# Hybrid attention block: top-k steps, pair values and early sparse scores moved in the order of work

**Trace summary.** The page is one execution under the profiler, slowest core; times in us unless marked ns, Lnnn a source line. Parts: engine busy times, 40 slices in busy tenths (PEclk is TensorE's granted clock), DMA queues, the critical chain, the costliest instruction groups (busy, mean ns, idle before and its releaser), DMA issues.

```text
span 728.2 us, 9745 instructions
## 1 busy us (share of the span) xinstructions
PE 722.0 (99%) x3460; PEld 576.6 (79%) x3460; DVE 520.8 (72%) x754; ACT 336.8 (46%) x483; POOL 241.6 (33%) x197
## 2 busy tenths in 40 slices
PE   8999999999999999999999999999999999999998
PEld 5878878787776666788889988888888888888887
DVE  6355887899886865537656569695968778695972
ACT  6244753465567777722334353534344252535320
POOL 4005225011224653003301091815436180816610
PEclk9999999999999999999999999999999999999999
DMA  9409231311111202133190225151331505131102
GB/s 322 149 15 264 83 117 58 116 58 58 58 58 30 74 16 57 59 116 115 38 338 3 75 98 175 59 173 58 116 115 51 179 0 177 53 115 58 58 16 101
DMA packets 44037, 70.62 MB, mean 97 GB/s; under 512 B 2657, under 2 KB 27489, under 8 KB 44002
## 3 DMA queue, kind: packets, MB, share of 16 engines
q1 hardware_dynamic: 44000, 70.16, 29.5%
q10 hardware_dynamic: 2, 0.00, 0.0%
HBM read 65.71 MB, written 2.10 MB: 93 GB/s over the span
## 4 chain that ended last, share of the span: by engine, by line
PE 94%; DVE 3%; ACT 1%; POOL 1%; issue 1%; DMA 0%; DVEq 0%; ACTq 0%
PE ps L1804 8%; PE ps L1803 8%; PE ps L1802 8%; PE ps L421 7%; PE ps L423 7%; PE ps L422 7%; PE ps L1830 6%; PE ps L1832 6%; PE ps L1831 6%; PE ps L414 6%; PE ps L416 5%; PE ps L415 5%; PE ps L1684 1%; PE ps L1620 1%; PE ps L1654 1%; PE ps L1716 1%
## 5 line engine op out<-in xcount | busy, mean ns | idle before, releaser
L1802 PE MATMUL ps<-b_hi,cut_hi 128*128 128x512 f32 (+1 forms) x280 | 104.1, 372 | 0.0
L1803 PE MATMUL ps<-b_lo,cut_hi 128*128 128x512 f32 (+1 forms) x280 | 103.9, 371 | 0.0
L1804 PE MATMUL ps<-b_hi,cut_lo 128*128 128x512 f32 (+1 forms) x280 | 103.9, 371 | 0.0
L421 PE MATMUL ps<-cut_hi,a_hi 128*128 128x512 f32 x224 | 90.3, 403 | 0.0
L423 PE MATMUL ps<-cut_hi,a_lo 128*128 128x512 f32 x224 | 87.7, 392 | 0.0
L422 PE MATMUL ps<-cut_lo,a_hi 128*128 128x512 f32 x224 | 87.6, 391 | 0.0
L909 ACT ACTIVATE qo_sb<-ps 128x512 f32<-128x512 f32 x32 | 19.2, 599 | 135.7 <-PE ps L1804 91.0
L631 POOL TENSOR_TENSOR a_lo<-qo_sb,a_hi 128x512 fp32r<-128x512 f32 x49 | 78.2, 1617 | 5.6 <-ACT a_hi L919 5.6
L405 DVE TENSOR_TENSOR cut_lo<-raw,cut_hi 128x2048 fp32r<-128x2048 f32 (+2 forms) x33 | 52.1, 1579 | 27.9 <-ACT cut_hi L397 27.9
L397 ACT ACTIVATE cut_hi<-raw 128x2048 fp32r<-128x2048 f32 (+2 forms) x33 | 48.5, 1468 | 31.1 <-PE ps L416 22.7
L1803 PEld LDWEIGHTS ps<-b_lo,cut_hi 128*128 128x128 f32 x280 | 52.8, 188 | 9.1
(11 more groups left out here) (199 smaller groups left out, 1665.7 us busy)
## 6 DMA issues: line engine op xcount, KB each, us to landing
raw<-in_w_ff_dram SPq DMA_DIRECT2D x32, 1024.0 KB, 5.6
raw<-in_w_in_dram SPq DMA_DIRECT2D x16, 1024.0 KB, 5.7
gates<-in_x_dram SPq DMA_DIRECT2D x8, 512.0 KB, 5.9
raw<-in_w_out_dram SPq DMA_DIRECT2D x4, 1024.0 KB, 5.0
raw<-in_w_in_dram SPq DMA_DIRECT2D x4, 512.0 KB, 7.4
raw<-in_w_branch_sb_dram SPq DMA_DIRECT2D x2, 1024.0 KB, 5.1
raw<-in_w_branch_sa_dram SPq DMA_DIRECT2D x4, 512.0 KB, 6.2
out_dram<-gates SPq DMA_DIRECT2D x7, 256.0 KB, 2.0
```

Of the source, the lines that this page charges most:

```text
L421: nc.tensor.matmul(dst, l_hi, w_hi, start=start, stop=False)
L1802: T.matmul(dst, w_hi[:, w], b_hi[:, k, a:b], start=(k == 0), stop=False)
L1803: T.matmul(dst, w_hi[:, w], b_lo[:, k, a:b], start=False, stop=False)
L1804: mm = T.matmul(dst, w_lo[:, w], b_hi[:, k, a:b], start=False, stop=(k == KD - 1))
```

**Timings so far.**

| | us |
|---|---|
| median of 3 (730.05 to 730.27) | 730.05 |
| the profiled execution's time | 729.97 |
| its span | 728.2 |
| PE busy | 722.0 (99%) |
| DVE busy | 520.8 (72%) |
| ACT busy | 336.8 (46%) |
| a top-k step over 256 / 384 / 512 columns, start to start | 0.98 / 1.25 / 1.52 |
| DVE idle before each of the four scalings of the QSA heads | 1.28 |
| DVE idle before the last cut of VSB weights, 132.15 us | 1.52 |
| gate matmul, start to start | 0.23 |
| PE, last gate matmul before a sparse turn to the second one after it, no scores between (227.75 to 228.32) | 0.57 |
| the same with a pair of 128-column scores between (225.63 to 226.82) | 1.19 |
| that pair's four matmuls themselves (226.06 to 226.48) | 0.42 |

**Reference program.**

```python
h = rmsnorm(x)                                    # x: 512 tokens x 1024, float32
q_sb,k_sb,v_sb | q_sa,k_sa,v_sa | q_idx,k_idx,w_idx | g_sb,g_sa = split(h @ W_in)
# stick-breaking attention, 8 heads of 64, strictly causal
z = q_sb k_sb^T / 8
later = suffix_sum(log_sigmoid(-z)) - log_sigmoid(-z)
o_sb = exp(log_sigmoid(z) + later) @ v_sb
# sparse attention, 8 query heads, 2 key/value heads
score = sum_h w_idx[h] * relu(q_idx[h] k_idx^T)   # causal; the best 128 keys of each query are kept
o_sa = softmax(q_sa k_sa^T / 8 - slope * distance, kept keys only) @ v_sa
x = x + (sigmoid(g_sb) * (o_sb @ W_sb) + sigmoid(g_sa) * (o_sa @ W_sa)) @ W_out
x = x + relu(rmsnorm(x) @ W1)^2 @ W2
```

**Modification.** Five top-k steps go from the sparse turns to the QSA projection (one more after each of its four head sums, one more at its end). The weighted values of pair c-1 go from ahead of the gate matmuls and both sums of pair c to between its two sums. The scores of the first four head pairs of query block 0 are issued in one group, those of block 1 in two groups of two; later ones stay single. `score_bank` gives block 0's four pairs places of their own in the two PSUM banks, and block 1's alternating halves.

```diff
--- before.py
+++ after.py
@@ -428,6 +428,12 @@
         def gate_bank(f):
             return 6 if f == 0 or f >= 8 and f % 2 else 7
 
+        def score_bank(n):
+
+            b, r = divmod(n // 2, GQ)
+            a = (r * P, r % 2 * 2 * P, 0, 0)[b]
+            return bank(n % 2, a, a + (b + 1) * P)
+
         def sa_head(n):
 
             r, g = divmod(n % 8, SAKV)
@@ -1173,7 +1179,7 @@
                             V.tensor_copy(k_stack[:, :], k_in)
                             V.tensor_copy(q_stack[:, 4:8, :], q_in[:, 4:8, :]).then_inc(ix_ready, 1)
                         if g >= KSB:
-                            topk(1)
+                            topk(2 if g == QSA else 1)
                         head_scaled(4 * g + m)
                 else:
                     for m in range(TB):
@@ -1183,7 +1189,7 @@
                 if g in (KSB, QSA):
                     dve_cut(2 * g + 3)
                 if g in (KSB, QSA):
-                    topk(4)
+                    topk(5 if g == QSA else 4)
 
             def zset(h):
                 return ps[:, 3 * (h % 2) * S:3 * (h % 2) * S + ZW]
@@ -1214,12 +1220,12 @@
             def sa_logits(n):
 
                 w, j = (n // 8 + 1) * P, n % 4
-                dve.wait_ge(s_done, n + 1)
+                dve.wait_ge(s_done, 8 if n < 8 else n // 4 * 4 + 4 if n < 16 else n + 1)
                 dve.wait_ge(bias_done, n + 1)
                 dve.wait_ge(tri_done, 7 if n < 2 else 8)
                 if n >= 4:
                     dve.wait_ge(pt_done, n - 3)
-                V.tensor_tensor_reduce(out=sa_s[j][:, 0:w], in0=bank(n % 2, 0, w), in1=sa_bias[j][:, 0:w],
+                V.tensor_tensor_reduce(out=sa_s[j][:, 0:w], in0=score_bank(n), in1=sa_bias[j][:, 0:w],
                                        scale=-1.0, scalar=3.0e38, op0=ALU.add, op1=ALU.min,
                                        accum_out=snmax[:, j:j + 1]).then_inc(smax_done, 1)
 
@@ -1251,7 +1257,7 @@
                 V.tensor_scalar(sa_s[j][:, 0:w], sa_s[j][:, 0:w], rcp_l[:, j:j + 1], None, ALU.mult).then_inc(pn_done, 1)
                 if n < 32:
                     sa_logits(n)
-                topk(1 if n in (4, 7, 8, 9, 10, 11, 12, 15) else 0 if n < 20 else 60)
+                topk(1 if n in (8, 9, 10) else 0 if n < 20 else 60)
                 if n % 8 in (5, 6) and n < 32:
                     if n == 5:
                         dve.wait_ge(lo_done, SL_GATE + 5)
@@ -1675,14 +1681,15 @@
                 if k1 == KD:
                     mm.then_inc(gate_done, 1)
 
-            def sa_scores(pair):
-                b, r = divmod(pair, GQ)
-                if pair:
-                    pe.wait_ge(smax_done, 2 * pair)
-                for g in range(SAKV):
-                    p = slice(64 * g, 64 * g + 64)
-                    T.matmul(bank(g, 0, (b + 1) * P), qT_sa[p, r, b * P:(b + 1) * P],
-                             k_sa[p, 0:(b + 1) * P], start=True, stop=True).then_inc(s_done, 1)
+            def sa_scores(first, count=1):
+                if first:
+                    pe.wait_ge(smax_done, 2 * first)
+                for pair in range(first, first + count):
+                    b, r = divmod(pair, GQ)
+                    for g in range(SAKV):
+                        p = slice(64 * g, 64 * g + 64)
+                        T.matmul(score_bank(2 * pair + g), qT_sa[p, r, b * P:(b + 1) * P],
+                                 k_sa[p, 0:(b + 1) * P], start=True, stop=True).then_inc(s_done, 1)
 
             pe.wait_ge(const_cut, 1)
             pe.wait_ge(tr_out, 16)
@@ -1693,18 +1700,19 @@
                 if c == 0:
                     project_part(VSB, 1, 3).then_inc(proj_done, 1)
                 gate(2 * c)
+                gate(2 * c + 1, 0, 5 if c else 2)
+                sum_later(2 * c)
                 if c:
                     weighted_values(c - 1)
-                gate(2 * c + 1, 0, 2)
-                sum_later(2 * c)
-                gate(2 * c + 1, 2, 6)
+                    gate(2 * c + 1, 5, 6)
+                else:
+                    gate(2 * c + 1, 2, 6)
                 sum_later(2 * c + 1)
                 if c == 3:
                     pe.wait_ge(a_done, 7)
-                    sa_scores(0)
+                    sa_scores(0, 4)
                 gate(2 * c + 1, 6, 8)
             weighted_values(3)
-            sa_scores(1)
 
 
             def sa_turn(n):
@@ -1736,7 +1744,10 @@
                     gate(15, *((0, 2), (2, 3))[pair - 14])
                 sa_turn(2 * pair + 1)
                 if pair < 14:
-                    sa_scores(pair + 2)
+                    if pair in (2, 4):
+                        sa_scores(pair + 2, 2)
+                    elif pair >= 6:
+                        sa_scores(pair + 2)
                     gate(8 + pair // 2, 4 * (pair % 2) + 2, 4 * (pair % 2) + 4)
                 if pair and pair % 2 == 0:
                     sa_values(pair // 2 - 1)
```

**Forecast.** TensorE (PE) was taken to bound the kernel, never idle for over 0.4 us. Gains of 2.3 us against costs of 2.4 us summed to +0.1 us, 730.1 us; 730.0 us was expected, range 728.2 to 731.3 us.

**After the run.** Slower: a run takes 0.51% more time than it did.

| | us |
|---|---|
| before, median of 5 (729.98 to 730.27) | 730.05 |
| after, median of 5 (733.51 to 734.24) | 733.7 |
| ratio, 95% interval | 1.0051 (1.004 to 1.0062) |
| span of the profiled execution, before / after | 728.2 / 732.0 |
| PE busy, before / after | 722.0 / 721.2 |

The change makes the kernel 3.65 us slower. PE's work has hardly changed, its granted clock is full in all slices again (mean 1.000 in both profiles); so what came in are waits. The view of waits lists them: PE between 100 and 330 us of the kernel after; columns are waiter, the one waited for, us in total, times, the longest.

What follows compares the result with a forecast made beforehand.

Steps and rivals of the forecast that it cites:

- The values move saves 0.6 us: In the stick-breaking pairs, placing the values directly behind a sum saves one matmul-shape switch per pair, about 0.2 us times three.
- VectorE enters the first pair 1.25 us late: Wider top-k steps in the V projection delay VectorE by 1.25 us; TensorE waits about 1.2 us in the first pair.
- Another 1.2 us at the third pair's first sum: Eight 512-wide slots after the second pair add 2.3 us, the softplus starts late, and TensorE waits another 1.2 us.
- Fewer steps at the sparse turns give back 0.8 us: Fewer top-k steps at turns 7, 11 and 12 remove some 0.8 us of TensorE's waits for VectorE.
- Groups of scores save 0.9 us: Merging score insertions saves 0.2 us per merge; with the wider ones about 0.9 us is left.
- The count of insertions: Grouping was said to take four score insertions away, one of which already stood beside the values.

**Why the prediction was wrong.**

The kernel took 733.7 us (730.05 us before) where 730.0 us was forecast, within 728.2 to 731.3; a slower kernel had been given a chance of 0.14. The main cause: the weighted values, moved away from between two gate blocks, had covered the time in which ScalarE empties the PSUM bank that both blocks use. Without them TensorE waits 1.37 us three times, 4.1 us. With the values move alone the kernel took 733.79 us against 729.80 us for the kernel before on the same chip; with the change kept but neighbouring gate blocks in different banks it took 731.17 us, and the three waits were gone.

- **The values move saves 0.6 us, 0.2 us per pair for one switch between matmul shapes: this is the step that failed.** It counted only the switches, had no term for a wait on ScalarE, and did not ask what ScalarE did during the 2.3 us of values. The diff had the question in it: `gate(2c)` is followed at once by `gate(2c+1)`, `gate_bank` gives both bank 7, and the second waits for the first one's exponential (`gate_exp`). The trace of before had the price: a gate exponential of 0.58 us starting at 188.25, behind a softplus step begun at 187.07, while the last gate matmul started at 187.39. That puts the next matmul into this bank at least 1.44 us behind it (188.25 + 0.58 - 187.39) instead of 0.23. The saving was not there either. From the sum's last small matmuls to the values PE needed 0.53 us, to a gate matmul 0.36 us, and this takes back the two slow starts of 0.1 us each that went (ahead of the values and behind the sum). Moved alone, the values cost 3.99 us, as three waits of 1.37 us and no saving do, within 0.15 us.
- **VectorE enters the first pair 1.25 us late, and TensorE waits 1.2 us there: right.** VectorE's last copy of V came 1.17 us later, and TensorE lost 1.14 us in this pair.
- **Another 1.2 us at the third pair's first sum: right in mechanism, hidden in the result.** With the values put back ahead of the second gate block it is 1.4 us, with the banks separated 1.5 us. In the changed kernel it does not show, as TensorE had lost 2.7 us to ScalarE by then. So the parts do not add up: 3.99 us for the values alone and 1.03 us for the top-k steps alone make 5.0 us, and together with the score groups they cost 3.65 us.
- **Fewer steps at the sparse turns give back 0.8 us: right in mechanism, too small.** With the top-k steps moved alone, TensorE's lag, how far it is behind the kernel before at the same instruction, fell by 1.26 us from turn 6 to turn 12, 0.88 us of it at the two turns with a listed wait before (0.4 and 0.2 us).
- **Groups of scores save 0.9 us: wrong in size, nearly nothing is left.** With groups and top-k steps and the values in their old place the kernel took 730.76 us, with the steps alone 730.83 us, which the intervals do not separate. Merging does remove TensorE work, and more per merge than the 0.2 us forecast: four pairs in one group took 1.09 us to the next gate matmul where one pair had taken 0.42, so a pair in a group costs 0.22 us and a separate one at a turn 0.62. TensorE's lag falls by 0.62 us at turn 2, where a score insertion is gone. But a TensorE that reaches the turns sooner waits there for VectorE again: with the values put back and the groups in place the listed waits at turns are 0.5 us in three places, at turns 4, 8 and 13, with the steps alone none. The prediction took the saving whole, though by its own reading VectorE set the pace at these turns.
- **The count of insertions was off too:** the diff takes five away, not four, one beside the values and four at turns (behind turns 1, 3, 7 and 11).
- **The sum.** 2.3 us of gains and 2.4 us of costs were forecast. Put right by the runs: the values +4.0 us, the first pair +1.1 us, the third pair 0 as it is hidden, the sparse turns and their scores -1.3 us (lag up by 0.24 us ahead of turn 0 and down by 1.57 us in the turns), which makes 3.8 us. The profiled spans differ by 3.8 us and the median times by 3.65 us.

The rule that would have raised the question is in the Trainium skill, page "Perfetto Trace Analysis", section "Matmuls": independent matmul groups should rotate through different PSUM banks, so that emptying one overlaps the next group. By that rule the runs agree: same bank 3.6 us of listed waits, two banks none, the order being the same.

**What to carry to other kernels.**

When work is moved out from between two users of one buffer, ask first what other engine used that time: look up the wait of the second user, then take from the trace when the releasing engine ends, its queue ahead included. A filler on the bounding engine is worth the wait that it covers, here 1.37 us each, and not only the switches at its edges. Waits behind one another do not add: a new wait early hides a later one of another engine, so undoing a single part gives back less than its own price (here 2.7 us, for a part that cost 4.0 us alone).

**What was unexpected of the hardware.**

Putting 2.3 us of 64-column value matmuls next to the sum's small f32 matmuls instead of between gate matmuls brought nothing: the move from 128x128 f32 sum matmuls took 0.53 us to the values and 0.36 us to a gate matmul, against 0.32 us from a gate matmul to the values. The number of shape changes alone was no measure of their cost.

One VectorE instruction was much longer in one place than in another. The mask behind the sixteenth step of query block 2 is the same instruction in both kernels; the first line is VectorE's timeline before, the second VectorE's after, the third GpSimd's (POOL) after:

```profile
181.04 0.36 DVE L1076 TENSOR_SCALAR topm<-topm 128x384 f32<-128x384 f32 x1
165.52 1.53 DVE L1082 TENSOR_SCALAR topm<-topm 128x384 f32<-128x384 f32 x1
162.21 4.62 POOL L614 TENSOR_TENSOR cut_lo<-raw,cut_hi 128x2048 fp32r<-128x2048 f32 x1 [33.85 <-ACT cut_hi L397]
```

In all four kernels with the top-k steps moved it took 1.53 to 1.55 us and ended 0.2 us after GpSimd's subtraction did; in the two without, it ran while GpSimd had nothing in hand and took 0.36 us. That GpSimd held it up is not shown by an experiment of its own. The prediction had no term for it. It cost TensorE at most the gap of 0.54 instead of 0.23 us in the kernel with the banks separated, as VectorE was idle again before the second cut of the same pair (0.39 us with the values put back).
